# TensorE's first work on a zeroed tile with its own signal, the input transposed tile by tile, and the attention mask added on the diagonal blocks alone

### What is the reference?

```python
h = layer_norm(concat([pad, meta, x]), ln_in_g, ln_in_b)
proj = h @ w_in                      # 1024 x 7176, in seven sections
y_m = mlstm_branch(xm, o_pre, i_pre, f_pre, ...)
# differential attention: 8 heads, two score matrices for each, blocks of 128 queries
mask = (kpos[None, :] <= qpos[:, None]) & valid[None, :]
s1 = einsum('bqhd,bkhd->bhqk', q1, k1); s2 = einsum('bqhd,bkhd->bhqk', q2, k2)
a1 = softmax(where(mask, s1, NEG)); a2 = softmax(where(mask, s2, NEG))
y_a = norm(einsum('bhqk,bkhv->bqhv', a1 - lam * a2, v))
merged = sigmoid(ga) * (y_m @ w_branch_m) + sigmoid(gb) * (y_a @ w_branch_a)
h = layer_norm(ALPHA * h + merged @ w_out, ln1_g, ln1_b)
h = layer_norm(ALPHA * h + group_moe(h, w_router, ..., w_gate, w_up, w_down), ln2_g, ln2_b)
```

### What was edited?

Three things. The memset of `mparts`, a tile of 272 bf16 columns that is used much later, goes first on GpSimd, and TensorE waits for that one step alone and multiplies this zero tile by itself 26 times; then come the constants, `crow` and its transpose, and 14 more products, in place of 16 of the float32 identity. The turning of the input is divided: for the first four blocks of columns, tiles 0 and 1 are turned as soon as they are normalized, and tile 2 follows when it is; the other four blocks keep their order. In the attention, the wide mask tile `ahead_w` (its memset, its two copies, its 416-column products, one for each score matrix) is dropped; the scores open their own columns, and the 128-column triangle `ahead_b` is added on the diagonal block alone, once for each block of queries and each score matrix.

```diff
@@ -143,7 +143,6 @@
     group_sum = perm("group_sum", [P, NE])
     unitno = perm("unitno", [1, UNITS])
     chan = perm("chan", [P, 81])
-    mrow_at = top[0]
     mrow = perm("mrow", [MH, S])
     at_col = perm("at_col", [P, 3, MH])
     em_col = perm("em_col", [P, TT, MH])
@@ -168,8 +167,6 @@
     rinv = perm("rinv", [P, 2, TT, 2])
     ssq, vea, rstda = (nc.alloc_sbuf_tensor_at(n, [P, TT * AH], F32, offset=stats8_at + 64 * i)
                        for i, n in enumerate(("ssq", "vea", "rstda")))
-    AHEAD = 144 + S
-    ahead_w = nc.alloc_sbuf_tensor_at("ahead_w", [P, AHEAD], BF16, offset=mrow_at)
     work = (top[0] + 63) // 64 * 64
 
     def at(name, shape, offset, dt=F32):
@@ -632,8 +629,8 @@
     @block.gpsimd
     def _(pool):
         own = Steps(pool, s.pool)
-        for t, v in ((ident, 0.0), (late, 0.0), (ahead, 0.0), (before, 1.0), (one, 1.0), (one_b, 1.0), (first, 0.0), (ve, 1.0), (mparts, 0.0),
-                     (minus_half, -0.5)):
+        for t, v in ((mparts, 0.0), (ident, 0.0), (late, 0.0), (ahead, 0.0), (before, 1.0), (one, 1.0), (one_b, 1.0), (first, 0.0),
+                     (ve, 1.0), (minus_half, -0.5)):
             own(pool.memset(t[:], v))
         own(pool.memset(wif_parts[:].bitcast(F32), 0.0))
         own(pool.memset(xm[:, :, 0:CONV - 1], 0.0))
@@ -690,12 +687,6 @@
             pool.memset(wgt[META_ROWS, b, 2, 0:240], 0.0).then_inc(s.vm_ones, 1)
             pool.wait_ge(s.vm_ones, 3 + 2 * b)
 
-        pool.wait_ge(s.mb_done, MH)
-        pool.wait_ge(s.masks_ready, 4)
-        pool.memset(ahead_w[:], 0.0).then_inc(s.masks_ready, 1)
-        pool.wait_ge(s.masks_ready, 5)
-        pool.tensor_copy(ahead_w[:, META:META + P], ahead_b[:]).then_inc(s.masks_ready, 1)
-        pool.tensor_copy(ahead_w[:, AHEAD - P:AHEAD], ahead_b[:]).then_inc(s.masks_ready, 1)
         pool.wait_ge(s.var8, 1)
         pool.tensor_tensor(rstd8[:], ve8[:], minus_half[:, 0:TT * MH], ALU.pow).then_inc(s.rstd8_ready, 1)
         pool.wait_ge(s.vara, 1)
@@ -1770,20 +1761,39 @@
             for _ in range(n):
                 mm(ps[:, bank_no, 0:P], ident[:], ident[:], start=True, stop=True)
 
-        pe.wait_ge(s.consts, 1)
-        pe.wait_ge(s.crow_in, 128)
-        pe.transpose(ps[:, 3, 0:81], crow[:], ident[0:81, 0:81]).then_inc(s.rows_t, 1)
-        keep_warm(2, 16)
-        pe.wait_ge(s.xn_ready, 2)
-        pe.wait_ge(s.x1_ready, 1)
-        for k in range(KB):
-            if k >= 4:
-                pe.wait_ge(s.h_odd if k % 2 else s.h_even, (k - 4) // 2 + 1)
+        def warm_up(n):
+
+            for _ in range(n):
+                mm(ps[:, 2, 0:S], mparts[:, 0:P], mparts[:], start=True, stop=True)
+
+        def turn_early(k):
+
             c = slice(P * k, P * k + P)
             b = 4 + k % 4
             pe.transpose(ps[:, b, 0:META], xt[0:META, 0, c], ident[0:META, 0:META])
             pe.transpose(ps[:, b, META:META + P], xt[:, 1, c], ident[:])
-            pe.transpose(ps[:, b, META + P:S], xt[:, 2, c], ident[:]).then_inc(s.ht_t, 1)
+
+        def turn_last_tile(k):
+
+            pe.transpose(ps[:, 4 + k % 4, META + P:S], xt[:, 2, P * k:P * k + P], ident[:]).then_inc(s.ht_t, 1)
+
+        pe.wait_ge(s.pool, 1)
+        warm_up(26)
+        pe.wait_ge(s.consts, 1)
+        pe.wait_ge(s.crow_in, 128)
+        pe.transpose(ps[:, 3, 0:81], crow[:], ident[0:81, 0:81]).then_inc(s.rows_t, 1)
+        warm_up(14)
+        pe.wait_ge(s.xn_ready, 1)
+        pe.wait_ge(s.x1_ready, 1)
+        for k in range(4):
+            turn_early(k)
+        pe.wait_ge(s.xn_ready, 2)
+        for k in range(4):
+            turn_last_tile(k)
+        for k in range(4, KB):
+            pe.wait_ge(s.h_odd if k % 2 else s.h_even, (k - 4) // 2 + 1)
+            turn_early(k)
+            turn_last_tile(k)
 
         def width(section, c0):
             return S - c0 if section not in (WM, WA) else T
@@ -1968,13 +1978,14 @@
             if h >= 2:
                 pe.wait_ge(s.exp_done, 2 * (h - 1))
             b = 4 + 2 * (h % 2)
-            for half in range(2):
-                mm(ps[:, b + half, 0:AHEAD], ident_b[:], ahead_w[:], start=True, stop=False, skip_group_check=True)
             for t, (c0, n) in enumerate(((0, 144), (144, S))):
                 for half in range(2):
                     r = slice(AD * half, AD * half + AD)
-                    last = mm(ps[:, b + half, c0:c0 + n], qa[r, h, P * t:P * t + P], ka[r, h, 0:n], start=False,
-                              stop=True, skip_group_check=True)
+                    mm(ps[:, b + half, c0:c0 + n], qa[r, h, P * t:P * t + P], ka[r, h, 0:n], start=True,
+                       stop=False, skip_group_check=True)
+                for half in range(2):
+                    last = mm(ps[:, b + half, c0 + n - P:c0 + n], ident_b[:], ahead_b[:], start=False, stop=True,
+                              skip_group_check=True)
             last.then_inc(s.s_done, 1)
 
         for kh in range(2):
@@ -1986,7 +1997,6 @@
             stream_piece(VA, hi_h, lo_h, 0, KB - 1, kh)
         pe.wait_ge(evac[QA], KB + 2)
         pe.wait_ge(s.wr_ready, 2)
-        pe.wait_ge(s.masks_ready, 7)
         pe.wait_ge(s.va_ready, 3)
         attend(0)
         attend(1)
```

### What does the profiler show before the change?

How to read it: one execution, slowest core, us unless ns; L and a number is a source line. 1 busy time by engine, 2 the same in 40 slices (tenths; PEclk the granted TensorE clock), 3 DMA queues, 4 the chain that set the end, 5 groups by cost and what they waited for, 6 DMA issues and landing times.

```text
span 778.7 us, 12250 instructions
## 1 busy us (share of the span) xinstructions
PE 740.8 (95%) x4334; PEld 450.5 (58%) x4335; DVE 335.4 (43%) x783; ACT 253.5 (33%) x537; POOL 29.0 (4%) x59
## 2 busy tenths in 40 slices
PE   6999999999999999999999999999999898898894
PEld 5978789998889999743333333333333332333341
DVE  6687566545768777574212221222212212202205
ACT  5675535546767555421111101111111101111111
POOL 3032000000001000000000000000000000000000
PEclk9999999999999999999999999999999999999998
DMA  9795313335040866999999999999999999999994
GB/s 278 310 348 216 144 74 138 137 157 217 2 187 30 324 274 239 390 367 385 425 426 425 425 425 431 428 423 429 429 423 431 428 423 431 429 421 433 426 421 167
DMA packets 38530, 251.41 MB, mean 323 GB/s; under 512 B 6129, under 2 KB 13394, under 8 KB 24162
## 3 DMA queue, kind: packets, MB, share of 16 engines
q1 hardware_dynamic: 38352, 250.94, 78.9%
q10 hardware_dynamic: 146, 0.04, 0.0%
HBM read 249.92 MB, written 1.05 MB: 322 GB/s over the span
## 4 chain that ended last, share of the span: by engine, by line
PE 72%; SPq 14%; DMA 6%; DVE 4%; issue 1%; ACT 1%; ACTq 0%; DVEq 0%
PE ps L2194 28%; PE ps L1798 8%; PE ps L1800 8%; PE ps L1799 8%; DMA gate_x<-in_w_gate_e_dram 6%; SPq L583 3%; PE ps L2144 3%; SPq L602 2%; SPq L572 2%; PE ps L1875 2%; PE ps L2151 2%; PE ps L2132 2%; SPq L586 2%; DVE xc L1204 1%; DVE wlo L1190 1%
## 5 line engine op out<-in xcount | busy, mean ns | idle before, releaser
L2194 PE MATMUL ps<-raw,xg 128*64 128x512 f32 x512 | 117.0, 607 | 9.0 <-DMA raw<-in_w_gate_e_dram 5.9
L1798 PE MATMUL ps<-hi_h,whi 128*128 128x272 f32 (+1 forms) x384 | 111.6, 291 | 0.4 <-DVE wlo L1121 0.3
L1800 PE MATMUL ps<-hi_h,wlo 128*128 128x272 f32 (+1 forms) x384 | 109.3, 285 | 0.0
L1799 PE MATMUL ps<-lo_h,whi 128*128 128x272 f32 (+1 forms) x384 | 109.0, 284 | 0.0
L1121 DVE TENSOR_TENSOR wlo<-raw,whi 128x512 fp32r<-128x512 f32 x128 | 82.6, 687 | 38.6 <-ACT whi L751 38.0
L2194 PEld LDWEIGHTS ps<-raw,xg 128*64 128x64 f32 x512 | 38.0, 140 | 85.2 <-issue 75.8
L751 ACT CAST whi<-raw 128x512 fp32r<-128x512 f32 (+1 forms) x128 | 74.1, 619 | 14.6 <-PE ps L1800 12.3
L1798 PEld LDWEIGHTS ps<-hi_h,whi 128*128 128x128 f32 x384 | 72.3, 188 | 4.3 <-issue 2.5
L1800 PEld LDWEIGHTS ps<-hi_h,wlo 128*128 128x128 f32 x384 | 72.4, 188 | 0.0
L1799 PEld LDWEIGHTS ps<-lo_h,whi 128*128 128x128 f32 x384 | 72.3, 188 | 0.0
L2194 PE MATMUL ps<-gate_x,xg 128*64 128x512 f32 x256 | 57.1, 594 | 7.7 <-DMA gate_x<-in_w_gate_e_dram 7.7
(11 more groups left out here) (367 smaller groups left out, 1152.6 us busy)
## 6 DMA issues: line engine op xcount, KB each, us to landing
raw<-in_w_up_e_dram SPq DMA_DIRECT2D x16, 2048.0 KB, 34.1
gate_x<-in_w_gate_e_dram SPq DMA_DIRECT2D x16, 2048.0 KB, 37.1
raw<-in_w_down_e_dram SPq DMA_DIRECT2D x16, 2048.0 KB, 34.3
raw<-in_w_gate_e_dram SPq DMA_DIRECT2D x15, 2048.0 KB, 36.4
raw<-in_w_in_dram SPq DMA_DIRECT2D x28, 1024.0 KB, 9.1
down_x<-in_w_down_e_dram SPq DMA_DIRECT2D x8, 2048.0 KB, 38.0
up_x_right<-in_w_up_e_dram SPq DMA_DIRECT2D x16, 1024.0 KB, 38.8
up_x_left<-in_w_up_e_dram SPq DMA_DIRECT2D x8, 2048.0 KB, 37.7
```

The costliest lines, as they stand in the source:

```text
L1798: mm(o, w1, hi[:, k, c0:c0 + n], start=(k == 0), stop=False)
L1799: mm(o, w1, lo[:, k, c0:c0 + n], start=False, stop=False)
L1800: last = mm(o, w2, hi[:, k, c0:c0 + n], start=False, stop=(k == KB - 1))
L2194: last = mm(ps[r0:r0 + SLOTS, bank_no, :], lhs[:, k % 4, k // 4, :], w[:, k % 2, 512 * c:512 * c + 512], start=(k == 0), stop=(k == KB - 1))
```

### How fast was the old version?

| | before |
|---|---|
| median of 3 runs | 781.57 us (780.5 to 782.05) |
| the profiled execution | 780.76 us, span 778.7 us |
| TensorE matmul (PE) busy | 740.8 us, 95% |
| VectorE (DVE), ScalarE (ACT) busy | 335.4 us, 253.5 us |
| DMA | 251.41 MB, mean 323 GB/s |
| chain that ended last | PE 72%, issuing of DMA (SPq) 14%, DMA 6%, DVE 4% |

### Faster or slower?

The kernel needs nearly the same time, 0.18% more.

| | before | after |
|---|---|---|
| median of 20 runs | 780.48 us (779.98 to 782.05) | 782.35 us (780.75 to 783.65) |
| ratio to before, 95% interval | 1 | 1.0018 [1.0012, 1.0024] |
| the profiled execution | 780.76 us, span 778.7 us | 783.28 us, span 781.2 us |

The change made the kernel slower by 0.18%, about 1.4 us by the ratio. The span of the profiled execution is 2.5 us longer.

What follows compares the result with a forecast made beforehand. It took TensorE, by its own filling, to bound the start, and TensorE as the chain in the attention. Gains of 1.75 us at the start and 0.5 in the attention summed to 2.2 us, giving 779.4 us, range 777.9 to 781.3.

Steps and rivals of the forecast that it cites:

- The start's path: Start: TensorE's filling ends last; after the change VectorE's weight split does, its second block starting near 12.25 us, not 14.01.
- The start's gain: Start: VectorE's second block of columns comes 1.75 us earlier, and the high and low parts and XM's products follow.
- the sum: Whole kernel: 1.75 us from the start plus 0.5 us from the attention, 2.2 us gained.
- The attention: Attention, TensorE as the chain: four 128-column mask products replace two wide ones, gaining 0.07 x 8 = 0.5 us.
- the count of columns: Attention masks: 512 columns in place of 832, by columns 0.14 us less for a head.
- the allowance for standing between the scores: Attention: masks between score products bring more weight loads, so half the column gain is counted, 0.07 us a head.
- strongest other way: Attention: masks break the score products' pairing, 0.5 us more a head, 4 us over eight, time 784; slower given 0.07.
- The way to the end: After the start: TensorE releases later transfers, so the shift should reach the experts and the end nearly whole.

### Why was the prediction wrong?

It forecast 779.4 us (777.9 to 781.3), 2.2 us less than the 781.57 measured before: 1.75 us gained at the start and 0.5 in the attention. Measured were 782.35 us, and 1.0018 times the time of the kernel before. The main cause is the attention: with the new attention alone the kernel took 782.82 us beside 781.2, 1.0017 times the time, [1.0008, 1.0026]; with the new start alone 780.84 beside 781.2, 0.9995 times, [0.9986, 1.0004], because the granted clock takes back what the start gains. Against the forecast both fell short, the start by 1.4 us and the attention by 1.8.

**The start's path: right.** The prediction said that TensorE's filling ended last, that behind the change VectorE's split of the first weights would, and that VectorE's second block of columns would start near 12.25 us in place of 14.01. The trace after has two blocks from 11.81 on, 1.02 us for both, so the second starts near 12.3.

**The start's gain: the step that failed is that the products of XM, the first section, would follow at their old pace.** They began 1.2 us earlier (15.15 against 16.38), but 0.23 us apart in place of 0.126, at a granted clock of 0.50, until 19.8 us; OG, the next section, began 0.8 us later than before. The term left out is TensorE's own clock. Ahead of the fall TensorE had made its last product of the filling by 8.7 us, stood idle for 0.40 us, turned the first four blocks until 11.3, and stood idle for 1.12 us more. In the kernel before it went from the filling into the turning without a break, and the clock stayed at 1.00. With nine products of the zero tile in the longer gap, and nothing else changed, the clock stayed at 1.00 and OG began at 39.3 us in place of 41.5. In times: the new start with the old attention went from 0.9995 to 0.9971 [0.9959, 0.9983] of the kernel before when its gap was filled, and the whole change from 1.0018 to 0.9994 [0.9985, 1.0003]. Both differences are 0.24%, 1.9 us: the price of the fall. So the gain of the start was sized well (1.75 forecast, 1.1 by the spans of the traces and 2.3 by the ratio where the clock held), and a price of its own size was not in the sum. In the two traces with the gap filled XM begins at 14.46 and 14.72 us in place of 16.38, 1.9 and 1.7 earlier; OG then comes only 1.4 and 1.2 earlier, for the larger part because XM's products catch up with the split of their next weights, a wait that the sum didn't have either.

The Trainium skill's page "TensorE: Matmul & The Clock Gate", section "What's actually happening", has a half clock of 1.2 GHz as the default, which activity of TensorE lifts to 2.4 GHz. The traces agree on the two levels: 272 columns in 0.227 and in 0.126 us, granted clock 0.50 and 1.00.

**The attention: the term with the wrong sign.** The prediction counted columns (512 for 832), took 0.14 us less for a head, and halved it, because the masks would stand between the score products: a gain of 0.07 a head. Measured is a loss of about 0.17 a head: 1.63 us from the last transpose to the next section's product in place of 1.46, and 6.25 to 6.30 us from head to head in place of 6.06 to 6.16, in each of the traces with the new attention and with either start. Over eight heads that is 1.4 us; the runs give 1.3 us where the old start stood (ratio 1.0017), and 1.8 us where the new start stood with its gap filled (0.9994 against 0.9971). The masks did get cheaper (0.22 + 0.10 us between starts in place of 0.44, which the prediction took for 0.35), but the scores, cut in two by them, went from 0.91 to 0.44 + 0.66 us, and the first score product now starts 0.21 us behind the last transpose where the mask had started 0.11 behind it. What the run with the masks behind the scores, and the attention whole, shows is that the place costs, not the number: the same four mask products, behind all four scores, took 0.21 us, the scores 0.91, a head 5.97 us, and the kernel 0.9973 times the time of the kernel before [0.9961, 0.9985], with the clock falling at the start all the same. There the last transpose is 1.32 us ahead of the next section in place of 1.46, which is the 0.14 that the prediction had from the columns. So the count of columns was right, and the allowance for standing between the scores is the mis-sized term: 0.07 us a head was taken off, and 0.31 was the price (1.63 against 1.32). The prediction had named such a loss as its strongest other way, and priced it at 0.5 us a head; the loss is a third of that.

**The way to the end: right.** That later transfers are released by TensorE, so that a shift ahead of the experts reaches the end, holds in both directions: after the change the last stretch ahead of the experts was 2.4 us late (338.8 against 336.4) and the end 2.5; with the start alone and its gap filled it was 1.2 us early (335.2) and the end 1.1.

**What stays open.** The filling put products into the gap and took the idle time out of it at once, so whether the idle time or the lack of products lets the clock fall isn't told apart; the kernel before turned blocks for 4.0 us on end without a product and without an idle stretch, and kept its clock. The clock by stretches is known of profiled executions alone: at the start it fell in all four with the new start and no filling, and in none of the four others. Which step inside TensorE makes the broken scores longer was not tested. The weight loads (PEld) give a hint; these are of the head shown for the changed kernel:

```profile
195.81 0.30 PEld L1984 LDWEIGHTS ps<-ka,qa 64*128 64x128 f32 x4 [0.22 <-issue]
196.26 0.11 PEld L1987 LDWEIGHTS ps<-ahead_b,ident_b 128*128 128x128 bf16 x2
196.48 0.30 PEld L1984 LDWEIGHTS ps<-ka,qa 64*128 64x128 f32 x4
```

They start within 0.01 us of the products that need them (195.82, 196.26, 196.48), while the load for the mask behind a transpose in the kernel before started 0.11 us ahead of its product (194.33 for 194.44). Such late loads stand where products of 64 rows and of 128 rows follow each other: twice a head in the kernel before and with the masks behind the scores, four times in the changed kernel. Nor was the filled gap run together with the masks behind the scores.

### What carries over to other kernels?

Starting a stage earlier can open a gap behind it: here gaps of 0.40 and 1.12 us early in the kernel, with turning between, were followed by half the clock for 6.8 us, which took as much as the earlier start was worth, and cheap products in the gap kept the clock up. Cost a product by what stands beside it, not by its columns alone: here four short mask products between score products of another shape and type cost more than two long ones ahead of them, and moved behind the scores they cost less than either. Where a change has several parts, take each alone: here a neutral one, with a gain and a loss of equal size inside it, stood beside one that lost.

### What did the runs show of the hardware?

The granted clock reads 1.00 in the stretches from 0 to 8 us after the change, yet the 26 products of 272 columns took 5.63 us, 0.217 each in the mean, and the 14 behind them 1.79 us, 0.128 each: the early half pace doesn't show in that column, and is seen only in the products' own rows. Products of a tile of zeros were all that TensorE had made when its pace rose (with the start alone and its gap filled, the 26 took 4.99 us, 0.192 each in the mean, ahead of any other work), and with nine of them in the gap the clock stayed up in both kernels that had them.

The clock also falls late in the kernel, where it costs nothing. Among the experts TensorE waits at about 650 and 710 us for a transfer of weights, for 2.66 to 2.79 us each time. Behind 10 of these 16 waits in the eight traces the granted clock was 0.50 for 3 to 4 us, behind the other six it stayed at 1.00. The first wait in the kernel before, with the fall, and in the kernel with the new start alone, without it:

```profile
651.52 8.79 PE L2194 MATMUL ps<-raw,xg 128*64 128x512 f32 x32 [2.66 <-DMA raw<-in_w_gate_e_dram]
```

```profile
652.59 3.65 PE L2213 MATMUL ps<-raw,xg 128*64 128x512 f32 x16 [2.69 <-DMA raw<-in_w_gate_e_dram]
```

At the full clock the first 16 products took 3.65 us, and TensorE then stood idle for 1.33 us until the next weights came; at the half clock all 32 ran on end and used up that idle time. From the last stretch ahead of the experts to the end it is 442.3 us in both traces, with two falls and with none. So a wait of one and the same length is not always followed by a fall, and a fall costs time only where TensorE is what the rest waits for.
